# First modulation in the setup: weights by whole input chunks on two engines, against weights by quarters of the outputs, interleaved with the norm and the first projection

## The chip, the cores and the metric

The kernel runs on one core of one Trainium2 chip. The metric is the time of one execution on the device in microseconds; the three runs of the kernel before that are shown lie between 2035.92 and 2038.93 us, with a median of 2038.21 us.

## The reference, cut to what matters

A transformer block of depth 2 is followed by a second block; all of it is float32, with 512 tokens of width 1024. The change lies in the first lines of the first layer:

```python
cond = jax.nn.silu(c)                              # 1024 values
mod = cond @ ada_w[i] + ada_b[i]                   # 1024 x 6144 weights for a layer
sh1, sc1, g1, sh2, sc2, g2 = jnp.split(mod, 6, axis=-1)
h = rms_norm(x, norm_g[i, 0]) * (1 + sc1) + sh1
proj = h @ nsa_w_in                                # the first large product
```

Only `sh1` and `sc1` of layer 0 (2048 of the 6144 outputs, 8.4 MB of weights) are needed before the first product can start; the other parts of `mod` are made later, beside attention and the MLP.

## The kernel before

**Layout.** Activations lie channel-major: a tile of 128 partitions (channels) by 8 chunks by 512 tokens. A product of 1024 x 128 weights (a "unit") is 8 chunks of three TensorE matmuls each, since both operands are split in a high part and a low part: `ah` and `al` for the activations, `wh` and `wl` for the weights. A unit arrives by DMA in one of four slots of `raw`; ScalarE makes `wh` from it (`highs`), GpSimd makes `wl` (`low`, L803), TensorE multiplies, and the slot is free again. Semaphores named in the code set the order; each engine works through its own list.

**Setup.** SyncE issues all transfers in the order of its list. The 16 tiles of `ada0` (128 inputs by 1024 outputs, 512 KB, rows of 4 KB) hold `ada_w` for the shift (tiles 0 to 7) and the scale (8 to 15). The sum over the 1024 inputs is made on two engines. For the scale, TensorE takes tiles 8 to 11 with the weights as the stationary operand and one column of `cond` as the moving one (`scale_part`, 8 matmuls of one column each), and VectorE multiplies and adds tiles 12 to 15. VectorE also adds up all eight tiles of the shift (L1833, 1.3 us each) and TensorE then sums over partitions (`ada`, L1089). Meanwhile ScalarE squares `x` (`squares`), TensorE sums the squares (`square_sums`, L993), ScalarE takes the root, VectorE the reciprocal (`rms`), and TensorE spreads it over the partitions (`root_spread`, L1001).

**Norm and first product.** When scale and shift are there, `norm` makes for each chunk c: `first_place(c)`, the scaled chunk in PSUM (VectorE, L1724); `ah[:, c]`, the sum with the shift (ScalarE, L2600); `al[:, c]`, what is left (VectorE, L1742). `gemm_first` takes the chunks as they come: for each it does the six matmuls with `ah` (L973, L974) for the first three units, then the three with `al` (L978). The fourth unit and all later ones follow in `gemm` (L910 to L912).

```python
for k in range(DC):
    pe.wait_ge(high_made, ...)          # ah of chunk k
    for j in range(3): ... matmul(wh, high), matmul(wl, high)
    pe.wait_ge(*A_READY[name][k])       # al of chunk k
    for j in range(3): ... matmul(wh, low)
    if between: between(k)
```

`between` is not used by the first product before the change.

Of the kernel before, what the change touches and what calls it, by code (L numbers as in the profile page):

```python
# [13 lines left out]
P = 128  # L14
D = 1024
S = 512
# [30 lines left out]
for _name, _count in STAGES:  # L47
# [5 lines left out]
SMALL = (("ones", P), ("ident", P), ("prev", P), ("diag", P), ("cmp_add", SC * P),  # L53
         ("inv", 1), ("cT", DC), ("ada_b", 96), ("norm_g", 64), ("pe", 32), ("b1", 4), ("b2k", 1), ("b2v", HD),
# [3 lines left out]
         ("tri", HD), ("quarter", 4))  # L58
# [194 lines left out]
def build(nc, src, out):  # L253
# [57 lines left out]
    ada0 = at("ada0", w0, [P, 16, 1024])  # L311
    acc0 = at("acc0", w0 + 64, [P, 1024])
    acc1 = at("acc1", 16, [P, 1024])
# [103 lines left out]
    ada_in = [sem(f"ada_in{i}") for i in range(16)]  # L417
    first_in = sem("first_in")
    scale_part_made = sem("scale_part_made")
    scale_sum = sem("scale_sum")  # L420
    shift_made = sem("shift_made")
    cond_done = sem("cond_done")
    ada_first = sem("ada_first")
# [188 lines left out]
    def _(sp):  # L612
        early = slice(COL["inv"][0], COL["cT"][1])
# [68 lines left out]
        for n in (0, 8):  # L682
            sp.dma_start(ada0[:, n], src["ada"][n]).then_inc(ada_in[n], 16)
        for part in (slice(0, early.start), slice(early.stop, SMALL_COLS)):
            sp.dma_start(sm[:, part], src["small"][:, part]).then_inc(small_in, 16)
        for n in (1, 9):
            sp.dma_start(ada0[:, n], src["ada"][n]).then_inc(ada_in[n], 16)
        sp.dma_start(x[:], src["xT"]).then_inc(x_in, 16)
        for n in (10, 2, 11, 3, 12, 13, 14, 15):
            sp.dma_start(ada0[:, n], src["ada"][n]).then_inc(ada_in[n], 16)  # L690
        units(0, 1)
        for n in (4, 5, 6, 7):
            sp.dma_start(ada0[:, n], src["ada"][n]).then_inc(ada_in[n], 16)
        units(1, RING)
        sp.wait_ge(trig_made, 2)
        sp.dma_start(trscr, ang[:, 4:6]).then_inc(trig_kept, 16)

# [3 lines left out]
        units(RING, 10)  # L701
# [193 lines left out]
    def _(pe):  # L895
# [68 lines left out]
        def gemm_first(first, high, low, name, between=None):  # L964

            n = done[0]
            bank_free(n + 2)
            pe.wait_ge(lo_done, first + 3)
            for k in range(DC):
                pe.wait_ge(high_made, DC * NORMS.index(name) + k + 1)  # L970
                for j in range(3):
                    o, slot = ps[:, (n + j) % RING], (first + j) % RING
                    nc.tensor.matmul(o, wh[:, slot, k], high[:, k], start=k == 0, stop=False)  # L973
# [305 lines left out]
        def scale_part(k):  # L1279

            pe.wait_ge(ada_in[8 + k], 16)
            for m in range(8):
                nc.tensor.matmul(ps[:, 7, m:m + 1], ada0[:, 8 + k, m * P:(m + 1) * P], cond[:, k:k + 1],
                                      start=k == 0 and m == 0, stop=False)
        pe.wait_ge(cond_done, 1)
        for k in range(2):
            scale_part(k)
        pe.wait_ge(setup_done, 1)
        square_sums()
        for k in range(2, 4):  # L1290
            scale_part(k)
        root_spread(1)
        pe.wait_ge(scale_part_made, 4)
        for m in range(8):
            mm = nc.tensor.matmul(ps[:, 7, m:m + 1], acc1[:, m * P:(m + 1) * P], small("ones")[:, 0:1],
                                  start=False, stop=m == 7)
        mm.then_inc(scale_sum, 1)
        pe.wait_ge(ada_first, 8)
        ada(ps[:, 6, 0:8], acc0)
        u = FIRST["nsa_in"]  # L1300
        gemm_first(u, ah, al, "nsa_in")
# [31 lines left out]
        w2 = small("w2").rearrange("p (k c d) -> p k c d", k=2, c=2)  # L1333
        pe.wait_ge(h1_made, 2)
# [230 lines left out]
    def _(dve):  # L1565
# [208 lines left out]
        v.memset(eps[:], 1e-6)  # L1774
# [21 lines left out]
        for step in range(4):  # L1796
            angle(0, step)
        angle(1, 0)
        dve.wait_ge(small_in, 32)
        v.tensor_copy(ident_r[:], small("ident"))  # L1800
        v.tensor_copy(mask_r[:, 0], small("prev"))
        v.tensor_copy(mask_r[:, 1], small("diag"))
        v.tensor_scalar(neg_sinks[:], small("sinks"), -1.0, None, ALU.mult).then_inc(setup_done, 1)
# [21 lines left out]
        def so_far(i):  # L1825
            return ps[:, 2 * i:2 * i + 2].rearrange("p b s -> p (b s)")
        dve.wait_ge(cond_done, 1)
        for k in range(8):
            dve.wait_ge(ada_in[k], 16)
            if k == 0:  # L1830
                op = v.tensor_scalar(so_far(0), ada0[:, k], cond[:, 0:1], None, ALU.mult)
            else:
                op = v.scalar_tensor_tensor(out=acc0[:] if k == 7 else so_far(0), in0=ada0[:, k], scalar=cond[:, k:k + 1],  # L1833
                                            in1=so_far(0), op0=ALU.mult, op1=ALU.add)
            op.then_inc(ada_first, 1)
            if k < 3:
                angle(1, k + 1)
            dve.wait_ge(ada_first, k + 1)
            if k != 3:
                continue  # L1840
            for i in range(4):
                dve.wait_ge(ada_in[12 + i], 16)
                w = ada0[:, 12 + i]
                if i == 0:
                    op = v.tensor_scalar(so_far(1), w, cond[:, 4:5], None, ALU.mult)
                else:
                    op = v.scalar_tensor_tensor(out=acc1[:] if i == 3 else so_far(1), in0=w, scalar=cond[:, 4 + i:5 + i],
                                                in1=so_far(1), op0=ALU.mult, op1=ALU.add)
                op.then_inc(scale_part_made, 1)
                dve.wait_ge(scale_part_made, i + 1)  # L1850
            rms(1)

        def first_shift():
            dve.wait_ge(ada_sum, 1)
            ada_read_out(0, ps[:, 6, 0:8])
            v.tensor_copy(coef[:, 0, 1], mod[:, 0:8]).then_inc(shift_made, 1)
        dve.wait_ge(scale_sum, 1)
        link(v.tensor_tensor(ps[:, 7, 8:16], ps[:, 7, 0:8], small("ada_b")[:, 8:16], ALU.add))
        link(v.scalar_tensor_tensor(out=coef[:, 0, 0], in0=ps[:, 7, 8:16], scalar=1.0, in1=small("norm_g")[:, 0:8],
                                    op0=ALU.add, op1=ALU.mult))  # L1860
        norm("nsa_in", x, coef_at(0, 0), coef_at(0, 1), ah, al, root=False, after=first_shift, place=first_place)


# [59 lines left out]
        def attention(plan, early=None):  # L1923
# [54 lines left out]
            def copy(w):  # L1978
                g, kind, j = works[w]
                if kind == "cmp":  # L1980
                    return
                n = plan.nth[w]
                for b, (engine, cols) in enumerate(plan.copies):
                    if engine != "dve":
                        continue
                    dve.wait_ge(p_turned, plan.turn[w][b])
                    if plan.nsa and b == 2 and w in ADA_TURNS:
                        dve.wait_ge(ada_sum, 2 + ADA_TURNS[w])
# [101 lines left out]
        def ada_take(k):  # L2090

            dve.wait_ge(ada_sum, 2 * k + 5)
            turned = ps[:, 6, 2 * P:4 * P].rearrange("p (a f) -> p a f", a=2)[:, :, 0:P:32]
            at0 = 8 * (4 + k)
            link(v.tensor_tensor(mod[:, at0:at0 + 8].rearrange("p (a f) -> p a f", a=2), turned,
                                 small("ada_b")[:, at0:at0 + 8].rearrange("p (a f) -> p a f", a=2), ALU.add))

        def ada_fold(k):
            dve.wait_ge(ada_sum, 2 * k + 4)
# [422 lines left out]
    def _(act):  # L2522
# [21 lines left out]
        def squares(chunk, wait):  # L2544


            for c in range(DC):
                act.wait_ge(*wait)
# [62 lines left out]
        squares(x, (x_in, 16))  # L2611
# [6 lines left out]
        highs(0, RING)  # L2618
        act.wait_ge(shift_made, 1)
        highs_of_norm(ah, coef_at(0, 1))  # L2620
# [11 lines left out]
        def token_highs(kind, half):  # L2632

            act.wait_ge(x2_in[kind], 32)
            if kind:
# [400 lines left out]
```

## Time and profile before

| what | value |
|---|---|
| median of 3 runs | 2038.21 us (2035.92 to 2038.93) |
| the profiled execution | 2035.76 us, span of its instructions 2034.0 us |
| TensorE busy over the span | 1965.2 us (97%) |
| VectorE, GpSimd, ScalarE busy | 56%, 46%, 34% |
| mean granted TensorE clock | 0.993 |
| first matmul of the first product | 44.02 us after the span's start |
| first matmul of the fourth unit | 62.26 us |

The span begins with the first instruction, and times in rows are counted from there. TensorE's busy share is an average: the rest of the span is nearly all in the first 44 us. A time between brackets in a row is idle time of the engine ahead of it, with what ended it. Records of float32 matmuls come in twos, so that 4 matmuls in the code are 8 in the rows; transposes and matmuls of the split operands (`ah`, `wh` and so on) come once.

### The profile page before, as it was taken

The page shows a single profiled execution, that of the slowest core. Times are in us where ns is not written, and L with a number is a line of the kernel's source. Part 1 is how long each engine was busy: PE and PEld are TensorE (multiplying, and loading weights), DVE is VectorE, ACT ScalarE, POOL GpSimd, SP SyncE. Part 2 cuts the span into 40 slices and gives each one's busy share as a digit, 9 for nine tenths or more (in the row PEclk, how much of TensorE's full clock was granted, in tenths as well). Part 3 has the DMA queues.
Part 4 walks back from the last instruction along what each step waited for, and adds up shares of the span by engine and source line. Part 5 has one row for each costly group of instructions (what it writes and reads, how often), then busy time and mean ns, then how long its engine had stood idle before and what let it go on. Part 6 is the DMA issues. An engine that isn't in the chain of part 4 may idle for free.

```text
span 2034.0 us, 27018 instructions
## 1 busy us (share of the span) xinstructions
PE 1965.2 (97%) x10293; PEld 1616.8 (79%) x10293; DVE 1130.7 (56%) x1747; ACT 701.5 (34%) x1225; POOL 942.4 (46%) x552
## 2 busy tenths in 40 slices
PE   6998999999999999999999999999999999999997
PEld 5887776778888887877888888788897788888886
DVE  7575785973645567766322313786463368345163
ACT  3343564432222233554322223342343342222222
POOL 1465554465444445554544444542373345444442
PEclk9999999999999999999999999999999999999999
DMA  7775330646555523621332333222342223323331
GB/s 291 238 217 165 107 112 32 217 147 195 197 185 189 175 73 120 210 89 60 114 94 96 101 94 95 71 74 72 104 138 91 63 73 116 102 94 95 100 95 62
DMA packets 79989, 252.22 MB, mean 124 GB/s; under 512 B 12160, under 2 KB 12672, under 8 KB 79616
## 3 DMA queue, kind: packets, MB, share of 16 engines
q1 hardware_dynamic: 79872, 250.61, 38.2%
q8 instruction: 79, 1.29, 0.3%
q14 instruction: 38, 0.31, 0.0%
HBM read 235.21 MB, written 15.37 MB: 123 GB/s over the span
## 4 chain that ended last, share of the span: by engine, by line
PE 73%; issue 12%; POOL 7%; DVE 5%; ACT 3%; POOLq 0%; DVEq 0%; ACTq 0%
PE ps L910 20%; PE ps L912 20%; PE ps L911 20%; POOL wl L803 5%; PE ps L1196 2%; PE ps L1136 2%; ACT pr L2688 2%; PE ps L1168 1%; PE ps L1473 1%; DVE st L1948 1%; PE ps L1498 1%; POOL al L859 1%; PE ps L978 1%; POOL x L851 1%; PE ps L958 0%
## 5 line engine op out<-in xcount | busy, mean ns | idle before, releaser
L803 POOL TENSOR_TENSOR wl<-raw,wh 128x1024 fp32r<-128x1024 f32 x309 | 768.4, 2492 | 942.6 <-ACT wh L2541 942.4
L2541 ACT CAST wh<-raw 128x1024 fp32r<-128x1024 f32 x309 | 322.4, 1050 | 897.5 <-PE ps L912 832.6
L910 PE MATMUL ps<-ah,wh 128*128 128x512 f32 x904 | 357.7, 396 | 1.3 <-DVE pair L1878 1.3
L911 PE MATMUL ps<-ah,wl 128*128 128x512 f32 x904 | 352.4, 390 | 0.0
L912 PE MATMUL ps<-al,wh 128*128 128x512 f32 x904 | 352.2, 390 | 0.0
L910 PE MATMUL ps<-hh,wh 128*128 128x512 f32 x688 | 268.8, 391 | 2.0 <-DVE hl L2489 2.0
L911 PE MATMUL ps<-hh,wl 128*128 128x512 f32 x688 | 267.8, 389 | 0.0
L912 PE MATMUL ps<-hl,wh 128*128 128x512 f32 x688 | 267.7, 389 | 0.0
L910 PEld LDWEIGHTS ps<-ah,wh 128*128 128x128 f32 x904 | 170.2, 188 | 40.0 <-issue 3.1
L911 PEld LDWEIGHTS ps<-ah,wl 128*128 128x128 f32 x904 | 170.0, 188 | 36.4 <-issue 1.8
L912 PEld LDWEIGHTS ps<-al,wh 128*128 128x128 f32 x904 | 170.0, 188 | 35.9
L910 PEld LDWEIGHTS ps<-hh,wh 128*128 128x128 f32 x688 | 129.1, 188 | 30.6 <-DVE hl L2489 3.3
L912 PEld LDWEIGHTS ps<-hl,wh 128*128 128x128 f32 x688 | 129.1, 188 | 27.0
L911 PEld LDWEIGHTS ps<-hh,wl 128*128 128x128 f32 x688 | 129.1, 188 | 26.6
L910 PE MATMUL ps<-fh,wh 128*128 128x512 f32 x328 | 127.6, 389 | 0.0
L911 PE MATMUL ps<-fh,wl 128*128 128x512 f32 x328 | 127.6, 389 | 0.0
L912 PE MATMUL ps<-fl,wh 128*128 128x512 f32 x328 | 127.6, 389 | 0.0
L2688 ACT ACTIVATE pr<-ps,st 128x512 f32<-128x512 f32 (+1 forms) x192 | 94.1, 504 | 55.0 <-DVE st L1948 45.0
L2110 DVE TENSOR_SCALAR rs<-ps 128x512 f32<-128x512 f32 x64 | 44.2, 690 | 114.6 <-PE ps L912 109.6
L822 POOL TENSOR_SCALAR pr<-pr,st,gates 128x512 f32<-128x512 f32 (+3 forms) x128 | 81.1, 648 | 55.7 <-DVE st L1976 55.5
L1136 PE MATMUL ps<-ks,qs 128*128 128x256 f32 (+3 forms) x384 | 86.9, 332 | 5.9 <-ACT pr L2688 3.8
L2123 DVE TENSOR_TENSOR y<-ps,y 128x512 f32<-128x512 f32 x32 | 22.1, 691 | 125.7 <-PE ps L912 125.7
(402 smaller groups left out, 3261.4 us busy)
## 6 DMA issues: line engine op xcount, KB each, us to landing
raw<-in_units SPq DMA_DIRECT2D x309, 512.0 KB, 3.5
ada_mlp<-in_ada SPq DMA_DIRECT2D x64, 512.0 KB, 3.5
ada<-in_ada SPq DMA_DIRECT2D x16, 512.0 KB, 15.7
qs<-qscr SPq DMA_DIRECT2D x32, 256.0 KB, 3.3
ada_in<-in_ada SPq DMA_DIRECT2D x16, 512.0 KB, 3.7
ks<-kscr SPq DMA_DIRECT2D x24, 256.0 KB, 4.4
x<-in_xT SPq DMA_DIRECT2D x1, 2048.0 KB, 14.1
qscr<-rot_h SPq DMA_DIRECT2D x16, 128.0 KB, 2.4
```

Of the source, the lines that this page charges most:

```text
L803: nc.gpsimd.tensor_tensor(wl[:, slot], raw[:, slot], wh[:, slot].bitcast(F32), ALU.subtract).then_inc(lo_done, 1)
L822: op = nc.gpsimd.tensor_scalar(o, o, st[:, 2, n % 4, i:i + 1], gates[:, i, c:c + 1], ALU.mult, ALU.mult)
L851: nc.gpsimd.tensor_tensor(x[:, c], y[:, c], x[:, c], ALU.add).then_inc(x_new_pool, 1)
L910: nc.tensor.matmul(out_ap, wh[:, slot, k], high[:, k0 + k], start=first and k == 0, stop=False)
L911: nc.tensor.matmul(out_ap, wl[:, slot, k], high[:, k0 + k], start=False, stop=False)
L912: mm = nc.tensor.matmul(out_ap, wh[:, slot, k], low[:, k0 + k], start=False, stop=last and k == ks - 1)
L1136: nc.tensor.matmul(o, qs[:, Q_SLOT[j], i * P:(i + 1) * P], ks[:, slot, part, k0 * P:k1 * P], start=part == 0, stop=False)
L1196: mm = nc.tensor.matmul(ps[HD * h:HD * h + HD, bank, q[0] * P:(q[-1] + 1) * P], vv[:, kind, kb, col_v:col_v + HD], pt[:, n[h] % 4, place[k ...
L2110: link(v.tensor_scalar(rs[:, k % 2], b, 0.0, None, ALU.max))
L2123: v.tensor_tensor(y[:, c], bank(), y[:, c], ALU.add).then_inc(evac, 1)
L2541: a.copy(wh[:, slot], raw[:, slot]).then_inc(hi_done, 1)
L2688: a.activation(pr[:, n % 3, b * S + col:b * S + col + width], ps[:, plan.s_bank(w, b), col:col + width], ACT.Exp, bias=shift[:, i:i + 1], ...
```

## The change

The weights of the first modulation come in four quarters of 256 outputs each for the scale and for the shift (one DMA of 1 MB each, rows of 1 KB), as `ada0[:, q, w]` with w = 1 for the scale. For a quarter, `condition(q)` makes the sum over inputs on TensorE alone: `cond`, repeated over 32 columns, is the stationary operand, the weights are the moving one, in four column groups at once; 16 float32 matmuls of 256 columns. The sums lie in rows of PSUM bank 6; ScalarE copies them (`keep_rows`), TensorE turns them (`turn_rows`, four 128 x 128 transposes), VectorE adds the four parts and the bias and makes the gain (`first_coefs`). A quarter has the coefficients of two chunks; `first_norm` makes these two and goes on to the next quarter.

`gemm_first` now has `between=next_rows`: behind chunk 0, 2 and 4 stands `condition` of the next quarter, behind chunk 1, 3 and 5 its `turn_rows`. The first three units are also waited for one by one. VectorE's share of the sums is gone; four small copies (`ident_r`, the masks) go behind the norm. SyncE's list is in a new order, and the fourth unit and most of the table `small` come behind the quarters.

```diff
-        for n in (0, 8):
-            sp.dma_start(ada0[:, n], src["ada"][n]).then_inc(ada_in[n], 16)
...
+            for w in (1, 0):
+                sp.dma_start(ada0[:, q, w], src["ada"][DC * w:DC * w + DC, :, 256 * q:256 * q + 256].rearrange("k p m -> p k m")
+                             ).then_inc(ada_in[2 * q + w], 16)
...
+        units(0, 2)
+        ada_load_first(0)
+        units(2, 3)
+        for q in range(1, 4):
+            ada_load_first(q)
+        units(3, RING)
...
+        def condition(q):
+
+            for w in (1, 0):
+                pe.wait_ge(ada_in[2 * q + w], 16)
+                if q and w:
+                    pe.wait_ge(rows_read, q)
+                for r in range(2):
+                    for j in range(4):
+                        k = 4 * r + j
+                        mm = nc.tensor.matmul(ps[32 * j:32 * j + 32, 6, 256 * w:256 * w + 256],
+                                              cond[:, k:k + 1].to_broadcast([P, 32]), ada0[:, q, w, k],
+                                              start=r == 0, stop=r == 1)
+            mm.then_inc(rows_made, 1)
+
+        def turn_rows(q):
+
+            pe.wait_ge(rows_kept, q + 1)
+            for i in range(4):
+                mm = nc.tensor.transpose(ps[:, 6, i * P:(i + 1) * P], rows[:, q % 2, i * P:(i + 1) * P], small("ident"))
+            mm.then_inc(rows_turned, 1)
...
+        condition(0)
+        turn_rows(0)
         root_spread(1)
...
-        gemm_first(u, ah, al, "nsa_in")
+        gemm_first(u, ah, al, "nsa_in", between=next_rows, one_by_one=True)
...
+            dve.wait_ge(rows_turned, q + 1)
+            turned = ps[:, 6].rearrange("p (w c f) -> p w c f", w=2, c=2)[:, :, :, 0:P:32]
+            v.tensor_reduce(part(mod[:, 0:16]), turned, X, ALU.add).then_inc(rows_read, 1)
+            dve.wait_ge(rows_read, q + 1)
+            v.tensor_tensor(part(mod[:, 0:16]), part(mod[:, 0:16]), part(small("ada_b")[:, 0:16]), ALU.add).then_inc(shift_made, 1)
+            dve.wait_ge(shift_made, q + 1)
+            link(v.scalar_tensor_tensor(out=coef[:, 0, 0, 2 * q:2 * q + 2], in0=mod[:, 8 + 2 * q:10 + 2 * q], scalar=1.0,
+                                        in1=small("norm_g")[:, 2 * q:2 * q + 2], op0=ALU.add, op1=ALU.mult))
...
+        keep_rows(0)
+        highs(2, 3)
+        for q in range(4):
+            act.wait_ge(shift_made, q + 1)
+            for c in (2 * q, 2 * q + 1):
+                act.wait_ge(t_made, c + 1)
+                a.activation(ah[:, c], first_place(c), ACT.Identity, bias=mod[:, c:c + 1]).then_inc(high_made, 1)
+            if q < 3:
+                keep_rows(q + 1)
+        normed[0] += 1
+        highs(3, RING)
```

SyncE's list at the start of the kernel, before (a row is one DMA or a run of alike ones; `sm` is the table `small`, `ada_76` is `ada0`, `raw` a unit):

```order
L614 DMA sm<-in_small 128x9
L615 DMA pos_i<-in_pos 128x512
L683 DMA ada_76<-in_ada 128x1024 x2
L685 DMA sm<-in_small 128x1024
L685 DMA sm<-in_small 128x1656
L687 DMA ada_76<-in_ada 128x1024 x2
L688 DMA x<-in_xT 128x4096
L690 DMA ada_76<-in_ada 128x1024 x8
L622 DMA raw<-in_units 128x1024
L693 DMA ada_76<-in_ada 128x1024 x4
L622 DMA raw<-in_units 128x1024 x3
```

The same place after the change:

```order
L616 DMA sm<-in_small 128x685
L617 DMA pos_i<-in_pos 128x512
L690 DMA x<-in_xT 128x2048
L691 DMA x<-in_xT 128x2048
L624 DMA raw<-in_units 128x1024 x2
L687 DMA ada_76<-in_ada 128x8x256 x2
L624 DMA raw<-in_units 128x1024
L687 DMA ada_76<-in_ada 128x8x256 x6
L624 DMA raw<-in_units 128x1024
L698 DMA sm<-in_small 128x2004
```

`x` has moved ahead of the modulation's weights, two units too, and the weights are eight transfers of 1 MB instead of sixteen of half that.

TensorE's list from the first chunk of the first product on, before (nine matmuls a chunk, the next chunk right behind):

```order
L973 MATMUL ps<-ah,wh 128x512 [waits high_made,lo_done]
L974 MATMUL ps<-ah,wl 128x512
L973 MATMUL ps<-ah,wh 128x512
L974 MATMUL ps<-ah,wl 128x512
L973 MATMUL ps<-ah,wh 128x512
L974 MATMUL ps<-ah,wl 128x512
L978 MATMUL ps<-al,wh 128x512 [waits a_ready]
L978 MATMUL ps<-al,wh 128x512 x2
L973 MATMUL ps<-ah,wh 128x512 [waits high_made]
```

And after the change, from the end of chunk 0 to the start of chunk 2:

```order
L986 MATMUL ps<-al,wh 128x512 x2
L1296 MATMUL ps<-ada_76,cond 32x256 [waits rows_read,ada_in3]
L1296 MATMUL ps<-ada_76,cond 32x256 x7
L1296 MATMUL ps<-ada_76,cond 32x256 [waits ada_in2]
L1296 MATMUL ps<-ada_76,cond 32x256 x7
L981 MATMUL ps<-ah,wh 128x512 [waits high_made]
...
L986 MATMUL ps<-al,wh 128x512 [waits a_ready]
L986 MATMUL ps<-al,wh 128x512 x2
L1305 MATMUL ps<-sm,rows 128x128 [waits rows_kept]
L1305 MATMUL ps<-sm,rows 128x128 x3
L981 MATMUL ps<-ah,wh 128x512 [waits high_made]
```

The condition of the next quarter now stands between two chunks, and the transposes stand directly ahead of the chunk whose `high_made` needs what is made from them.

## Rows read from the trace of the kernel before

**Rows 1.** Busy time by stretch: PE, PEld, DVE, ACT, POOL, PEclk, DMA share, GB/s.

```profile
60.00:70.00 10.00, 10.00 (x46) 8.28 (x45) 7.63 (x8) 4.00 (x4) 6.80 (x3) 1.00 0.18 58
70.00:80.00 10.00, 10.00 (x46) 8.29 (x45) 1.30 (x3) 2.10 (x2) 5.98 (x4) 1.00 0.89 266
```

**Rows 2.** Timeline of TensorE in the setup: start us, us, line, names, shape, count.

```profile
32.14 2.06 PE L1001 MATMUL ps<-rs,sm 128*128 128x128 f32 x8
...
44.02 0.76 PE L973 MATMUL ps<-ah,wh 128*128 128x512 f32 x1 [2.88 <-ACT ah L2600]
44.59 0.63 PE L974 MATMUL ps<-ah,wl 128*128 128x512 f32 x1
...
47.94 0.40 PE L973 MATMUL ps<-ah,wh 128*128 128x512 f32 x1
...
62.26 0.39 PE L910 MATMUL ps<-ah,wh 128*128 128x512 f32 x1
```

**Rows 3.** Timeline of VectorE ahead of the first product.

```profile
37.55 0.17 DVE L1858 TENSOR_TENSOR ps<-ps,sm 128x8 f32<-128x8 f32 x1
37.76 0.17 DVE L1859 SCALAR_TENSOR_TENSOR coef<-ps,sm 128x8 f32<-128x8 f32 x1
37.96 1.42 DVE L1724 SCALAR_TENSOR_TENSOR ps<-x,coef,ps 128x512 f32<-128x512 f32 x2
41.18 0.17 DVE L1807 TENSOR_TENSOR mod<-ps,sm 128x8 f32<-128x8 f32 x1 [1.80 <-PE ps L1089]
41.38 1.78 DVE L1856 COPY coef<-mod 128x8 f32<-128x8 f32 x1
43.08 0.74 DVE L1724 SCALAR_TENSOR_TENSOR ps<-x,coef,ps 128x512 f32<-128x512 f32 x1
```

**Rows 4.** Timeline of ScalarE in the setup.

```profile
19.03 1.15 ACT L2551 ACTIVATE sq<-x 128x512 f32<-128x512 f32 x2 [14.96 <-DMA x<-in_xT]
...
30.95 1.04 ACT L2541 CAST wh<-raw 128x1024 fp32r<-128x1024 f32 x1 [3.45 <-DMA raw<-in_units]
...
45.49 0.69 ACT L2600 ACTIVATE ah<-ps,coef 128x512 fp32r<-128x512 f32 x1 [0.45 <-DVE ps L1724]
```

**Rows 5.** DMA queues, from 20 to 36 us: packets, MB, share of 16 engines.

```profile
q1 hardware_dynamic: 1793, 6.54, 102.3%
```

**Rows 6.** The same from 181 to 184 us, where pieces are small.

```profile
q1 hardware_dynamic: 1346, 0.20, 38.6%
```

**Rows 7.** Timeline of TensorE where small float32 matmuls stand between large ones.

```profile
394.31 0.40 PE L912 MATMUL ps<-al,wh 128*128 128x512 f32 x1
394.54 0.38 PE L1246 MATMUL ps<-sm,tt 128*128 128x128 f32 x2
394.86 0.43 PE L993 MATMUL ps<-tt,sm 128*32 128x128 f32 x8
395.10 0.62 PE L993 MATMUL ps<-zw,sm 128*32 128x128 f32 x16
```

**Rows 8.** ScalarE's copies of a PSUM bank, line 2707: ns min/median/max.

```profile
L2707 ACT COPY pt<-ps x48: 478/587/643, 189.5 to 892.3; 128x512 f32<-128x512 f32 x32, 128x384 f32<-128x384 f32 x16
```

**Rows 9.** GpSimd's timeline from 38 to 46 us.

```profile
38.47 6.98 POOL L803 TENSOR_TENSOR wl<-raw,wh 128x1024 fp32r<-128x1024 f32 x3 [4.05 <-ACT wh L2541]
```

**Rows 10.** VectorE's copy of line 1820, alike to that of line 1856.

```profile
L1820 DVE COPY coef<-mod x3: 171/171/171, 351.5 to 725.2; 128x8 f32<-128x8 f32 x3
```

**Rows 11.** TensorE's timeline at two pauses in attention.

```profile
194.65 3.60 PE L1121 MATMUL ps<-kcs,qs 128*128 128x64 f32 x16 [2.27 <-ACT pr L2688]
...
277.32 1.95 PE L1121 MATMUL ps<-kcs,qs 128*128 128x64 f32 x16 [0.99 <-ACT pr L2688]
```

**Rows 12.** Busy time by stretch at the same places; columns as in rows 1.

```profile
195.00:201.00 6.00, 6.00 (x28) 5.34 (x29) 3.15 (x7) 0.00 (x0) 3.52 (x6) 0.50 0.57 176
202.00:206.00 4.00, 4.00 (x34) 3.27 (x31) 3.73 (x9) 2.05 (x5) 1.05 (x1) 1.00 0.41 131
280.00:283.00 3.00, 3.00 (x10) 1.07 (x10) 2.90 (x6) 0.18 (x1) 1.98 (x3) 0.50 0.53 175
```

More of the change, by code:

```diff
@@ L612, in _ @@
     def _(sp):
-        early = slice(COL["inv"][0], COL["cT"][1])
+        early = slice(0, COL["quarter"][1])
         sp.dma_start(sm[:, early], src["small"][:, early]).then_inc(first_in, 16)
@@ L680, in ada_load_mlp, with ada_load_first @@
             sp.dma_start(ada_mlp[:, n % RING], src["ada"][16 + ADA_NSA + n]).then_inc(adc_in[n % RING], 16)
-        for n in (0, 8):
-            sp.dma_start(ada0[:, n], src["ada"][n]).then_inc(ada_in[n], 16)
[L684 to L694, printed above, removed]
+        def ada_load_first(q):
+            for w in (1, 0):
+                sp.dma_start(ada0[:, q, w], src["ada"][DC * w:DC * w + DC, :, 256 * q:256 * q + 256].rearrange("k p m -> p k m")
+                             ).then_inc(ada_in[2 * q + w], 16)
+        sp.dma_start(x[:, 0:4], src["xT"][:, 0:4]).then_inc(x_half, 16)
+        sp.dma_start(x[:, 4:8], src["xT"][:, 4:8]).then_inc(x_in, 16)
+        units(0, 2)
[4 more added lines that the diff above has]
+        units(3, RING)
+        sp.dma_start(sm[:, early.stop:], src["small"][:, early.stop:]).then_inc(small_in, 16)
         sp.wait_ge(trig_made, 2)
         sp.dma_start(trscr, ang[:, 4:6]).then_inc(trig_kept, 16)
+        units(RING, 6)
         sp.wait_ge(trig_kept, 16)
@@ L962, in gemm_pairs, with gemm_first @@
                 done[0] += tokens // P // 2
-        def gemm_first(first, high, low, name, between=None):
+        def gemm_first(first, high, low, name, between=None, one_by_one=False):
             n = done[0]
             bank_free(n + 2)
-            pe.wait_ge(lo_done, first + 3)
+            if not one_by_one:
+                pe.wait_ge(lo_done, first + 3)
             for k in range(DC):
@@ L972, in gemm_first @@
                     o, slot = ps[:, (n + j) % RING], (first + j) % RING
+                    if one_by_one and k == 0:
+                        pe.wait_ge(lo_done, first + j + 1)
                     nc.tensor.matmul(o, wh[:, slot, k], high[:, k], start=k == 0, stop=False)
@@ L1277, in mlp, with next_rows @@
                 u += 8
[L1279 to L1284, printed above, removed]
-        pe.wait_ge(cond_done, 1)
[L1286 to L1291, printed above, removed]
-        root_spread(1)
[L1293 to L1299, printed above, removed]
+        def condition(q):
[15 more added lines that the diff above has]
+            mm.then_inc(rows_turned, 1)
+        def next_rows(k):
+            q = k // 2 + 1
+            if q < 4 and k % 2:
+                turn_rows(q)
+            elif q < 4:
+                condition(q)
+        pe.wait_ge(first_in, 32)
+        square_sums()
+        pe.wait_ge(cond_done, 1)
+        condition(0)
+        turn_rows(0)
+        root_spread(1)
         u = FIRST["nsa_in"]
-        gemm_first(u, ah, al, "nsa_in")
+        gemm_first(u, ah, al, "nsa_in", between=next_rows, one_by_one=True)
         gemm(u + 3, RING - 3, ah, al)
@@ L1795, in _ @@
         link(v.tensor_scalar(ang[:, 1], ang[:, 0], small("inv"), None, ALU.mult))
[L1796 to L1803, printed above, removed]
+        for step in range(8):
+            angle(step // 4, step % 4)
+        rms(1)
         def ada_read_out(part, sums):
@@ L1861, in _, with first_coefs, part @@
-        norm("nsa_in", x, coef_at(0, 0), coef_at(0, 1), ah, al, root=False, after=first_shift, place=first_place)
+        def first_coefs(q):
+            def part(t):
+                return t.rearrange("p (w c) -> p w c", w=2)[:, :, 2 * q:2 * q + 2]
+            dve.wait_ge(rows_turned, q + 1)
[6 more added lines that the diff above has]
+                                        in1=small("norm_g")[:, 2 * q:2 * q + 2], op0=ALU.add, op1=ALU.mult))
@@ L1864, in _ @@
+        first_norm()
+        dve.wait_ge(small_in, 16)
+        v.tensor_copy(ident_r[:], small("ident"))
+        v.tensor_copy(mask_r[:, 0], small("prev"))
+        v.tensor_copy(mask_r[:, 1], small("diag"))
+        v.tensor_scalar(neg_sinks[:], small("sinks"), -1.0, None, ALU.mult).then_inc(masks_made, 1)
         rots = [0]
@@ L2542, in highs, with squares @@
             over_units(act, first, min(last, UNITS), high)
-        def squares(chunk, wait):
+        def squares(chunk):
             for c in range(DC):
-                act.wait_ge(*wait)
+                act.wait_ge(x_half if c < 4 else x_in, 16)
                 if c >= 2:
@@ L2610, in _ @@
         act.wait_ge(setup_done, 1)
-        squares(x, (x_in, 16))
+        squares(x)
+        highs(0, 2)
         act.wait_ge(ang_done, 2)
```

91 lines of the change are left out of this document (38 added, 53 removed).

## The prediction

> **What bounds the kernel now.** I read the table by stretches first. From 60 us on TensorE is busy 10.00 of every 10 us [rows 1], and the page has it at 97% over the span. The setup is the place where it is not: the first matmul of the first product starts at 44.02 us, and the fourth unit starts at 62.26 us [rows 2]. From the fourth unit on nothing but TensorE's own list is waited for in these rows, so what the change does to the time is, one for one, what it does to that 62.26. The question is only when the first three units' 72 matmuls are done.
>
> The timelines then tell what the 44 us are made of. `x` lands just before 19.03, where ScalarE's squares begin [rows 4]: up to it and with it 5.83 MB were issued (4.6 KB and 0.26 MB of tables and positions, four tiles of 0.524 MB, 1.37 MB of `small`, 2.10 MB of `x`). VectorE is the last to know the scale (37.76) and the shift (41.18), then loses 1.78 us to a copy of eight columns [rows 3], which takes 0.17 us in three other places [rows 10]; GpSimd was in its 2.3 us instructions then [rows 9]. So a VectorE instruction that works in SBUF alone can wait for GpSimd.
>
> **Start of the product after the change.** The bytes up to and with quarter 0 are 5.86 MB: 0.35 of `small`, 0.26, `x` 2.10, two units 1.05, the quarter 2.10. That is what stood up to `x` before, so at the old packet price the quarter lands at 19.0. But its pieces are 1 KB, where the weights came in 4 KB rows. No row shows 1 KB pieces. Two rows bound them: 1793 packets in 16 us at 102.3% of 16 engines are 146 ns for 3.65 KB [rows 5]; 1346 packets in 3 us at 38.6% are 13.8 ns for 149 bytes [rows 6]. On the line between them 1 KB takes 47 ns, so 16 engines move 349 GB/s against 410: a quarter takes 6.0 us, not 5.1. I take the line, hence 19.9; no loss at all would be 19.0.
>
> The Trainium skill ("DMA: Bandwidth & Descriptors", Specifications) states that pieces from 512 bytes up go at the full rate. By it the start would be 0.9 us earlier; no row here decides it.
>
> Then a chain on four engines, in order:
> - The second half of `condition(0)`. Its 16 matmuls are 32 records of 256 columns. Between the two groups of line 993 eight records of 128 columns take 0.24 us [rows 7], 0.03 each; 32 of twice the columns make 1.9, with the fixed part of a group 2.0. Before its first dense stretch TensorE runs at the lower level (44.02 to 47.94: nine matmuls in 3.92 us, 0.44 each, where the other 63 take 14.32 up to 62.26, 0.227 each [rows 2]; 1.2 and 2.4 GHz), so half of the condition costs 1.9: 21.8.
> - ScalarE's copy of the bank, 0.59 [rows 8]: 22.4. By then its own list (squares, two casts of 1.05, sines, root) should be done: `x` comes some 7 us earlier than before.
> - Four transposes: two and the step to the next take 0.32 [rows 7]; four with the tail 0.6, at the lower level 1.2: 23.6.
> - `root_spread` stands behind them on TensorE, 2.06 [rows 2]: 25.7. Meanwhile ScalarE casts the third unit and GpSimd subtracts, 1.05 and 2.3 us from 22.4 on, to 25.8, and the bias' addition, SBUF alone, may wait for that as the copy did. Both say 25.8.
> - Gain 0.2, scaling 0.74 [rows 3], `ah` 0.69 [rows 4], hops 0.25: the first matmul at **27.7**, which is 16.3 earlier than 44.02. Bounds: 26.8 without the 1 KB price, 29.7 with 2 us more for condition, copies and hops.
>
> **Inside the product.** Before, the 72 matmuls followed each other with nothing between. Now TensorE's list has three conditions and three turns between the chunks, and it works in order.
> - 72 matmuls at 0.227: 16.3 us.
> - Three conditions, 2.0 each at the upper level: 6.0. Their weights are no wait: quarters land 6 us apart, at about 27, 33 and 39 with the third unit between, and TensorE comes to them at 31 or later, and then every 9 us.
> - Three turns. ScalarE's copy hides under the chunk ahead (0.6 against 2.0; behind it in ScalarE's list stand only the casts that wait for the turn anyway). But behind the transposes nothing is left to do until the next chunk's `ah`: transposes 0.6 and weight load 0.2, three small VectorE instructions at 0.2 (start to start at 37.55, 37.76, 37.96 [rows 3]), scaling 0.75, `ah` 0.69, hops 0.2; less the 0.23 of an ordinary step this is 2.8 us, three times: 8.4. What waits in that time is TensorE and everything behind it. SyncE waits for the eighth scaled chunk with the rotary table and units 6 to 9 behind it; that is some 4 us ahead of the end of the product, and these units are first asked for behind the product.
> - The clock. The first stretch is at the lower level as before (nine matmuls, 0.21 more each): 2.0. In attention TensorE fell to a granted 0.50 (1.2 GHz) after a pause of 2.27 us behind transposes, and again after 0.99 us followed by matmuls of 64 columns [rows 11, 12]. The new pauses are 2.2 us behind transposes, three times, with dense chunks around them. A fall costs half of the time that TensorE works at the lower level, and the rows have 3 us of it for the second and 6 us for the first: 1.5 to 3.0. I take 2.7 in all, one or two falls; bounds 0, and 4.5 for three of the shorter kind.
> - The fourth unit is now cast behind the last `ah`: 1.05 and 2.35, beside chunk 6 and 7's 4.1: 0.2 exposed.
>
> **Sum.** 27.7 + 16.3 + 6.0 + 8.4 + 2.0 + 2.7 + 0.2 = 63.3, against 62.26: **+1.0 us**. All that the early start gains is given back inside the product. The profiled execution (2035.76, 1.8 beyond its span) would become 2036.8; it lies 2.4 below the median of the runs shown, so against that median **2039.2**. From 0.2% (4.1 us) up the measurement tells it from no change, so this is no change.
>
> VectorE's removed sums (1.3 us each) were its longest work here, but after the change it is bounded by what comes from the others. The copies behind the norm (0.2 each) lie in VectorE's idle time until the first unit is done; without that cover they would cost 0.7.
>
> **Rivals.**
> *The pauses are cheaper.* For a gain above 4.1 us the product must be done by 58.1, that is, what is put between its matmuls must cost 14.1 rather than the 19.1 (6.0 + 8.4 + 2.0 + 2.7) at the same start. If the clock never falls in it and the small instructions and hops take 1.5 a turn instead of 2.8, it is 27.7 + 16.3 + 6.0 + 4.5 + 1.6 + 0.2 = 56.3, a gain of 6: 2032. Against it: each of these instructions has a row. Without falls alone it is 60.6, 1.7 faster, which counts as no change.
> *The pieces of 1 KB are slow* (the other side). From 233 GB/s down a quarter takes more than TensorE's 9 us a quarter and each one is waited for; already the start is late. At 200 GB/s quarter 0 lands 5.4 later than with no loss, the start is at 32.2 and the end, with 1 to 2 us of waits for later quarters, near 69: +7, 2045. For it: no row shows strided pieces of this size from HBM; against it: the 149-byte packets show how little a packet costs.
> *The product runs at the lower level.* The Trainium skill ("TensorE: Matmul & The Clock Gate", HAM oscillation — how this bites in real kernels) has a kernel where waits between bursts of matmuls send the clock back each time, so that every burst starts slow. In this kernel's rows that would be: 72 matmuls at 0.43 (31), three conditions at 3.8 (11.4), three turns at 3.4 (10.2), together 27.7 + 52.6 + 0.2 = 80.5: +18, 2056; with half of the product so, +9, 2047. For it: the fall at 194 us after one pause like these [rows 11, 12]. Against it: in the product before, the level rose behind nine dense matmuls [rows 2], and between two pauses there are eighteen and a condition.
> *It does not do what it says.* Where quarters are in long before they are asked for, nothing is overlapped but the start; that is in the sum already.
>
> **Chances.** No change as summed, from -3 to +4: 0.68. Cheaper pauses: 0.08. Slow pieces: 0.12. Lower level for half of the product or more: 0.12. Faster 0.08, within 0.2% 0.68, slower 0.24. The range for eight in ten: from the sum with early start and no falls (26.8 + 16.3 + 6.0 + 8.4 + 1.6 + 0.2 = 59.3, -3.0), and a little below for hops, 2034.5, up into the two slow cases, 2046.
>
> **What the trace will show.** Right: the first matmul of the product near 27.7, the last of its first three units near 63; three pauses of about 2.2 us on TensorE ended by ScalarE's `ah`, none ended by a DMA; the condition 2.0 us at the upper level. DMA from 14 to 38 us below 410 GB/s at full share. Wrong: pauses ended by `ada`'s DMA (slow pieces), matmuls 0.43 apart behind chunk 2 (clock), or pauses of 1 us.

## The result, and the profile after

Over 20 runs of each kernel on one chip the changed kernel takes 2039.17 us (2035.05 to 2041.71) and the kernel before 2035.78 us. The ratio is 1.0014, 95% interval 1.0008 to 1.0020, or 1.6 to 4.1 us slower. That is the forecast "no change" (within 0.2%), near its upper edge; on this chip the small loss is clear of noise. On two more chips, with the same two kernels, the ratio was 1.0001 (0.9992 to 1.0011) and 1.0005 (0.9996 to 1.0014), and there it is not. That the median falls on the forecast 2039.2 is partly luck. The forecast was +1.0 us on top of a median of three runs, 2038.21, which was 2.4 us above that of twenty. That the profiled execution falls on 2036.8 is partly luck too: its start came 0.4 later than forecast and its product took 0.8 less.

The profiled execution takes 2036.83 us, its span is 2034.6. These are TensorE's rows that answer to [rows 2] (start us, us, line, names, shape, count, and in brackets the idle time ahead with what ended it):

```profile
20.32 1.94 PE L1296 MATMUL ps<-ada,cond 128*32 128x256 f32 x16 [0.98 <-DMA ada<-in_ada]
22.96 1.11 PE L1305 MATMUL ps<-sm,rows 128*128 128x128 f32 x4 [0.71 <-ACT rows L2638]
23.87 1.91 PE L1009 MATMUL ps<-rs,sm 128*128 128x128 f32 x8
28.11 0.50 PE L981 MATMUL ps<-ah,wh 128*128 128x512 f32 x1 [2.33 <-ACT ah L2645]
...
30.39 1.93 PE L1296 MATMUL ps<-ada,cond 128*32 128x256 f32 x32
32.26 0.50 PE L981 MATMUL ps<-ah,wh 128*128 128x512 f32 x1
...
34.45 0.60 PE L1305 MATMUL ps<-sm,rows 128*128 128x128 f32 x4
37.27 0.50 PE L981 MATMUL ps<-ah,wh 128*128 128x512 f32 x1 [2.23 <-ACT ah L2645]
...
46.45 0.52 PE L981 MATMUL ps<-ah,wh 128*128 128x512 f32 x1 [2.23 <-ACT ah L2645]
...
50.28 1.93 PE L1296 MATMUL ps<-ada,cond 128*32 128x256 f32 x32
...
57.19 0.80 PE L981 MATMUL ps<-ah,wh 128*128 128x512 f32 x1 [2.23 <-ACT ah L2645]
...
62.90 0.39 PE L915 MATMUL ps<-ah,wh 128*128 128x512 f32 x1
```

The product starts at 28.11 instead of 44.02, and the fourth unit starts at 62.90 instead of 62.26. A start 15.9 us earlier has become an end 0.6 us later. Behind it lie 2034.6 - 62.90 = 1971.7 us, as before (2034.0 - 62.26 = 1971.7), so in these two profiles the whole difference is in the product. One thing said ahead of the prediction is not so: that TensorE's idle time is nearly all in the first 44 us. Of 68.8 us before the change 16.7 are there, and 52.1 lie behind:

```profile
44.00:2034.00 1990.00, 1937.86 (x10125) 1592.70 (x10125) 1100.34 (x1704) 687.57 (x1205) 934.34 (x545) 0.99 0.37 119
```

After the change 51.1 us of idle time lie behind the product, so it is nearly the same in both and bears little on this comparison. From 28 to 63 us TensorE waits for one thing alone, once ahead of the first chunk and in three pauses behind the turns; this is its whole table of waits there (us in total, times, longest):

```profile
PE ps L981 <- ACT ah L2645: 9.0, 4, 2.3
```

By stretches, with the columns of [rows 1], the granted clock falls to 0.50 twice, behind the second and the third pause:

```profile
28.00:46.00 18.00, 13.87 (x108) 9.31 (x108) 6.38 (x14) 3.42 (x7) 0.00 (x0) 1.00 0.99 352
46.80:50.20 3.40, 3.40 (x9) 2.30 (x7) 1.04 (x2) 0.20 (x1) 0.00 (x0) 0.50 0.00 0
...
57.20:60.40 3.20, 3.20 (x8) 2.52 (x9) 3.20 (x6) 1.47 (x2) 1.66 (x1) 0.50 0.67 233
```

VectorE's rows for the first two quarters answer to [rows 3]; the row of GpSimd behind them, to [rows 9]:

```profile
24.12 0.18 DVE L1848 TENSOR_REDUCE mod<-ps 128x4 f32<-128x16 f32 x1 [3.66 <-PE ps L1305]
24.33 1.97 DVE L1850 TENSOR_TENSOR mod<-mod,sm 128x4 f32<-128x4 f32 x1
...
35.29 0.17 DVE L1850 TENSOR_TENSOR mod<-mod,sm 128x4 f32<-128x4 f32 x1
...
23.93 2.34 POOL L808 TENSOR_TENSOR wl<-raw,wh 128x1024 fp32r<-128x1024 f32 x1 [3.53 <-ACT wh L2557]
```

The same addition of four columns takes 1.97 us while GpSimd works and 0.17 when it does not. The DMA, from 22 to 34 us, where pieces of 1 KB are nearly all (packets and rate; then the queue as in [rows 5]):

```profile
DMA packets 4134, 4.18 MB, mean 349 GB/s; under 512 B 64, under 2 KB 4133, under 8 KB 4133
...
q1 hardware_dynamic: 4133, 4.17, 109.3%
```

### The profile page after: what moved, and what is told of

It is laid out like the page before. It is cut to its first block, busy times and chain, and to the rows that moved or that the text cites. A ratio compares the mean times of both kernels' runs of the same rounds, so it can differ in the third digit from the quotient of the medians.

```text
span 2034.6 us, 27103 instructions
## 1 busy us (share of the span) xinstructions
PE 1960.0 (96%) x10341; PEld 1605.0 (79%) x10341; DVE 1117.5 (55%) x1743; ACT 703.3 (35%) x1229; POOL 944.0 (46%) x552
## 4 chain that ended last, share of the span: by engine, by line
PE 73%; issue 12%; POOL 7%; DVE 5%; ACT 3%; POOLq 0%; DVEq 0%; ACTq 0%
PE ps L915 20%; PE ps L917 20%; PE ps L916 20%; POOL wl L808 5%; PE ps L1204 2%; PE ps L1144 2%; ACT pr L2718 2%; PE ps L1176 1%; DVE st L1964 1%; PE ps L1495 1%; PE ps L1520 1%; POOL al L864 1%; PE ps L986 1%; POOL x L856 1%; PE ps L963 0%
```

## The experiments

All times are compared with the kernel before, run on the same chip. The edits are against the changed kernel. **Theory**: the early start is given back by the three pauses behind the turns, by the clock falls that follow them, and by the conditions on TensorE's path. **Rivals**: the quarters' DMA is the limit; the loss lies behind the product; multiplying under the fetch is worth the earlier start.

**The changed kernel again, on two more chips.**

> The changed kernel, unaltered, for a second profile on a chip shared with the next three. Theory (the clock inside the first product decides the rest of the difference): the fourth unit starts at 61 to 65 us, with two or three stretches of granted 0.50 between 28 and 62 us, 1.7 to 1.9 us of loss each; three pauses of 2.2 us ended by ah; ratio to before 1.0008 to 1.002. Rival (the loss lies behind the product): the fourth unit at 62.3 or earlier and the time still 2 us or more above before.

> The changed kernel, unaltered, on one more chip, since its two ratios so far differ (1.0014 and 1.0001). Theory (the product ends 0.6 to 1.8 us later than before, and its start and the number of clock falls in it vary between executions): ratio between 1.0000 and 1.0015, fourth unit at 62.5 to 64.5 with two to four stretches of granted 0.50. Rival (a loss behind the product that the profiles do not show): ratio above 1.002.

First matmul and fourth unit of the first:

```profile
25.89 0.50 PE L981 MATMUL ps<-ah,wh 128*128 128x512 f32 x1 [2.33 <-ACT ah L2645]
...
63.69 0.39 PE L915 MATMUL ps<-ah,wh 128*128 128x512 f32 x1
```

And of the second:

```profile
27.06 0.80 PE L981 MATMUL ps<-ah,wh 128*128 128x512 f32 x1 [2.33 <-ACT ah L2645]
...
65.90 0.39 PE L915 MATMUL ps<-ah,wh 128*128 128x512 f32 x1
```

The ratio of the second, 1.0005, is as the theory has it; that of the first, 1.0001, is below the 1.0008 to 1.002 that I expected, so the loss seen on the first chip is not found again there. The fourth unit of the second, 65.90, is 1.4 later than I expected. The spans are 2035.6 and 2037.7, so 1971.9 and 1971.8 lie behind the product: the rival that the loss is there has no support in any of the three profiles. The product takes 34.8, 37.8 and 38.8 us in the three, with the same instructions and the same three pauses. What differs is the clock. In the execution with 37.8 four stretches are at 0.50, from 27.0, 37.3, 47.5 and 57.8 us on, where I expected two or three; each costs 1.5 to 1.6 us, not 1.7 to 1.9. One of them:

```profile
37.30:40.60 3.30, 3.30 (x12) 1.95 (x14) 0.70 (x2) 0.00 (x0) 0.00 (x0) 0.50 1.04 424
```

In the execution with 38.8 three stretches are at 0.50, from 39.5, 49.8 and 60.0 us on, one behind each pause. Its first chunk is at the lower level as well, though the record of the granted clock reads 1.00 there: its matmuls are 0.42 apart.

```profile
27.65 0.63 PE L982 MATMUL ps<-ah,wl 128*128 128x512 f32 x1
28.07 0.63 PE L981 MATMUL ps<-ah,wh 128*128 128x512 f32 x1
...
27.00:32.60 5.60, 5.54 (x25) 3.55 (x29) 1.41 (x2) 0.60 (x2) 0.00 (x0) 1.00 1.10 348
```

So what the clock costs is read from the steps between matmuls, and the granted clock alone can miss a slow first chunk.

**Each turn one chunk earlier.**

```diff
         root_spread(1)
+        condition(1)
...
-            q = k // 2 + 1
+            q = (k + 3) // 2
             if q < 4 and k % 2:
-                turn_rows(q)
-            elif q < 4:
-                condition(q)
+                condition(q)
+            elif k < 5:
+                turn_rows(k // 2 + 1)
```

> condition(1) stands ahead of chunk 0, each turn behind the even chunk, each later condition behind the odd one, so that the coefficients of a quarter are made under a chunk and a condition. Theory (the pauses behind the turns, and the clock falls that follow them, are what the product loses): first chunk still at 28.1, then 72 matmuls 16.3, two conditions 3.8, three turns 1.8, one rest of a pause 0.6, clock 0 to 2: fourth unit at 50.6 to 52.6, 10 to 12 us earlier than in the changed kernel; about 2027 us, ratio to before 0.995 to 0.997. Rival 1 (the quarters' DMA is the limit behind the pauses): TensorE waits for ada at condition 1 and 2, the fourth unit is no earlier than 57, ratio 0.998 or more. Rival 2 (what follows the product is not ready earlier): the fourth unit near 52, but new waits for raw, wl or trig behind it, and less than half of it shows in the time.

The ratio is 0.9948 (0.9933 to 0.9963), 2024.81 us against 2037.84: faster than both kernels, and a little more than expected. The first chunk starts at 29.07, not at the expected 28.1, since the condition ahead of it waits for quarter 1. TensorE's rows, with one of the three turns:

```profile
28.07 1.07 PE L1296 MATMUL ps<-ada,cond 128*32 128x256 f32 x16 [0.70 <-DMA ada<-in_ada]
29.07 0.50 PE L981 MATMUL ps<-ah,wh 128*128 128x512 f32 x1
...
31.25 0.60 PE L1305 MATMUL ps<-sm,rows 128*128 128x128 f32 x4
31.60 0.48 PE L981 MATMUL ps<-ah,wh 128*128 128x512 f32 x1
...
51.60 0.40 PE L915 MATMUL ps<-ah,wh 128*128 128x512 f32 x1
```

And its stretch from the first chunk to the fourth unit, columns as before:

```profile
29.00:51.60 22.60, 22.45 (x152) 16.40 (x149) 12.93 (x26) 6.77 (x11) 2.48 (x1) 1.00 0.86 311
```

The three 2.2 us pauses are gone, the clock stays at 1.00, and the fourth unit starts 11.3 us earlier than in the changed kernel. The only wait for the DMA is 0.70 us, so the quarters' landing is no limit behind the pauses (rival 1). The span is 12.6 shorter (2022.0), so the gain is not lost behind the product (rival 2). What lies behind it does vary a little: 1970.4 us here, 1972.8 in the second profile of this kernel, 1971.7 to 1971.9 in the changed kernel's three.

**The same kernel, a second profile.**

> early_turn unaltered, a second profile: theory as for early_turn (fourth unit 50 to 52, no stretch of granted 0.50 between the second condition and the fourth unit), rival: falls of the clock in the product in this execution, fourth unit at 53 or later.

```profile
52.13 0.40 PE L915 MATMUL ps<-ah,wh 128*128 128x512 f32 x1
...
30.00:52.10 22.10, 21.94 (x148) 15.96 (x147) 12.67 (x25) 6.43 (x11) 2.49 (x1) 1.00 0.87 313
```

The fourth unit starts at 52.13, just above the 50 to 52 expected and below the rival's 53, and the clock does not fall between the second condition and it; the span is 2024.9. It is one execution.

**Only the condition earlier.**

```diff
         root_spread(1)
+        condition(1)
...
-            elif q < 4:
+            elif 1 < q < 4:
                 condition(q)
```

> Only condition(1) moves, from behind chunk 0 to ahead of it; the turns and the other two conditions stay where the change has them. Theory (early_turn's gain is 6.7 of pauses, 3.6 of clock falls and 1.9 of this condition, less a start about 1 us later): only the 1.9 is got here, less the later start; three pauses of 2.2 us stay, fourth unit at 61 to 63, ratio to before 0.9985 to 1.0005. Rival (TensorE's order around the first chunk is what gained, by its clock or by the earlier weights): fourth unit at 57 or earlier, ratio 0.9975 or less.

The ratio is 0.9993 (0.9984 to 1.0002), as the theory has it. In the profile:

```profile
29.80 0.80 PE L981 MATMUL ps<-ah,wh 128*128 128x512 f32 x1
...
37.89 0.50 PE L981 MATMUL ps<-ah,wh 128*128 128x512 f32 x1 [2.23 <-ACT ah L2646]
...
65.08 0.39 PE L915 MATMUL ps<-ah,wh 128*128 128x512 f32 x1
```

The pauses stay, and the fourth unit at 65.08 misses my 61 to 63: the start is later than I allowed for (29.80), and the clock fell four times in this execution, from 28.6, 38.8, 49.0 and 59.3 us on. What early_turn gained is thus not the condition's place alone.

**The pauses filled.**

```diff
                 turn_rows(q)
+                pe.wait_ge(rows_read, q + 1)
+                for _ in range(7):
+                    nc.tensor.matmul(ps[:, 6], wh[:, 0, 0], ah[:, 0], start=True, stop=True)
```

> Behind each turn, once VectorE has read it, TensorE does seven matmuls of 128x512 into the bank that was read, whose results nobody uses: 1.6 of the 2.2 us of each pause are filled, and nothing else is moved. Theory (the falls of the clock come from the pauses): no stretch of granted 0.50 between 30 us and the fourth unit; the two chunks that took 3.8 us take 2.05; fourth unit at 59 to 59.8, ratio to before 0.9990 to 1.0005, and less spread of the time than the changed kernel. Rival (the falls come from the conditions or transposes, or have nothing to do with the pauses): they stay, fourth unit at 62.5 to 64.5, ratio as the changed kernel.

One turn, the matmuls nobody uses (L1315 in this kernel), the chunk that waits for `ah`; then the fourth unit:

```profile
34.38 0.60 PE L1305 MATMUL ps<-sm,rows 128*128 128x128 f32 x4
35.25 1.88 PE L1315 MATMUL ps<-ah,wh 128*128 128x512 f32 x7 [0.27 <-DVE mod L1851]
37.22 0.50 PE L981 MATMUL ps<-ah,wh 128*128 128x512 f32 x1
...
59.75 0.40 PE L915 MATMUL ps<-ah,wh 128*128 128x512 f32 x1
```

And its stretch:

```profile
30.00:59.70 29.70, 28.66 (x194) 19.45 (x193) 12.67 (x25) 6.72 (x11) 2.49 (x1) 1.00 0.61 220
```

The distance from turn to chunk is the same 2.84 us, but the clock holds at 1.00, and the fourth unit is at 59.75 with a start at 26.41. The product takes 33.3, where it took 34.8 to 38.8. The six profiles with these pauses unfilled (the changed kernel's three, the one with only the condition earlier, and the two further down with larger pieces and with GpSimd waiting) have two to four stretches at 0.50 in the product; this one has none, and by the steps between its matmuls only its first chunk is slow. The conditions and the transposes are all still there, so TensorE standing still in the pauses is what the clock falls for. This is one profile. The median of the runs, 2034.56 us against 2037.99 for the changed kernel on the same chip, points the same way. The ratio, 0.9992 (0.9983 to 1.0001), is as expected. The spread of the time was not smaller: 5.9 us between the lowest and the highest, against 6.8 for the unaltered kernel beside it, which is too near to tell.

**All conditions first, nothing between the chunks.**

```diff
         root_spread(1)
+        for q in range(1, 4):
+            condition(q)
+            turn_rows(q)
...
-        gemm_first(u, ah, al, "nsa_in", between=next_rows, one_by_one=True)
+        gemm_first(u, ah, al, "nsa_in", one_by_one=True)
```

> All four conditions and turns ahead of the first chunk, nothing between the chunks. Theory (interleaved as written, the product gains nothing from an early start, since each pause and condition is put on its path): chunk 0 only at 40 to 41 (the last quarter lands at 37.3, then a condition, a copy, a turn), then 16.3 without a pause and 2 of low clock: fourth unit at 58.5 to 60, 3 to 4 us earlier than in the changed kernel; ratio to before 0.998 to 1.000. Rival (multiplying under the fetch is worth what the start is earlier, 12 us, less the conditions): fourth unit at 66 or later, ratio 1.003 or more.

```profile
39.16 1.93 PE L1296 MATMUL ps<-ada,cond 128*32 128x256 f32 x16 [0.76 <-DMA ada<-in_ada]
...
42.56 0.78 PE L981 MATMUL ps<-ah,wh 128*128 128x512 f32 x1
...
59.94 0.39 PE L915 MATMUL ps<-ah,wh 128*128 128x512 f32 x1
```

The ratio is 0.9987 (0.9978 to 0.9996). The product starts 14.5 us later than in the changed kernel's profile, and ends 3.0 us earlier. The start is 1.6 later than the end of what I expected, in part since the last condition ran at the lower level (1.93 for its half). Multiplying between the quarters, in the order that the change has, is worth less than nothing; norming while they are fetched is kept here.

**The same bytes in larger pieces.**

```diff
-                sp.dma_start(ada0[:, q, w], src["ada"][DC * w:DC * w + DC, :, 256 * q:256 * q + 256].rearrange("k p m -> p k m")
-                             ).then_inc(ada_in[2 * q + w], 16)
+                sp.dma_start(ada0[:, q, w].rearrange("p (a k) m -> p a (k m)", a=2),
+                             src["ada"][DC * w + 2 * q:DC * w + 2 * q + 2].rearrange("a p m -> p a m")).then_inc(ada_in[2 * q + w], 16)
```

> The eight transfers of the first modulation keep their bytes and places in SBUF, but take pieces of 4 KB in HBM (two whole rows of a tile) where the changed kernel takes eight pieces of 1 KB; so the weights are not those of the quarter, and the output is not the reference's. Theory (the pieces of 1 KB cost 47 to 51 ns where a quarter of a 4 KB piece costs 40): from 22 to 34 us 400 GB/s or more in place of 349, a quarter lands every 5.1 us in place of 6.0, the last one 4 us earlier; the first chunk about 1 us earlier, and the product hardly moved by the rest, since TensorE waits for no quarter behind the first: ratio within 0.002 of the changed kernel's. Rival (pieces of 512 bytes and more all go at one rate, and 349 has another reason, as the stride or the SBUF side): 349 stays, nothing moves.

From 22 to 34 us, and TensorE's second wait for quarter 0:

```profile
DMA packets 1274, 4.91 MB, mean 409 GB/s; under 512 B 78, under 2 KB 78, under 8 KB 1273
```

```profile
19.54 1.94 PE L1296 MATMUL ps<-ada,cond 128*32 128x256 f32 x16 [0.54 <-DMA ada<-in_ada]
```

409 GB/s in place of 349: the pieces of 1 KB are the reason, together with their stride in HBM, which went with them; which of the two it is, no run here tells apart. The time does not move (ratio 1.0007, 0.9997 to 1.0016; the fourth unit starts at 63.52), since only the start, 27.34, hangs on it.

**GpSimd out of the way of the first gain.**

`gain_made` is a new semaphore that VectorE raises behind each gain.

```diff
-        over_units(pool, 0, FIRST["nsa_out"] + RING, low)
+        low(0, 0)
+        low(1, 1)
+        pool.wait_ge(gain_made, 1)
+        low(2, 2)
+        low(3, 3)
+        over_units(pool, RING, FIRST["nsa_out"] + RING, low)
...
-            link(v.scalar_tensor_tensor(out=coef[:, 0, 0, 2 * q:2 * q + 2], in0=mod[:, 8 + 2 * q:10 + 2 * q], scalar=1.0,
...
+                                   in1=small("norm_g")[:, 2 * q:2 * q + 2], op0=ALU.add, op1=ALU.mult).then_inc(gain_made, 1)
+            dve.wait_ge(gain_made, q + 1)
```

> GpSimd's subtraction of the third unit waits until VectorE has made the first gain, and nothing else is moved. Theory (VectorE's addition in SBUF alone takes 1.97 instead of 0.17 since GpSimd works then): the addition of line 1851 takes 0.17 to 0.2, the first chunk starts 1.8 us earlier as measured from the end of the transposes (5.0 us before, now 3.2), with up to 0.7 of it lost again to the third unit's wl; product 1 to 1.8 us shorter. Rival (the 1.97 belongs to the first use of the instruction or of its operand): it stays at 1.97.

VectorE, then GpSimd, then TensorE in this kernel (L1856 is the addition, L1872 the scaling, L1015 `root_spread`):

```profile
24.83 0.16 DVE L1856 TENSOR_TENSOR mod<-mod,sm 128x4 f32<-128x4 f32 x1
...
26.42 1.41 DVE L1872 SCALAR_TENSOR_TENSOR ps<-x,coef,ps 128x512 f32<-128x512 f32 x2 [1.23 <-PE ps L1015]
...
25.27 2.34 POOL L809 TENSOR_TENSOR wl<-raw,wh 128x1024 fp32r<-128x1024 f32 x1 [4.22 <-DVE coef L1858]
...
28.01 0.79 PE L987 MATMUL ps<-ah,wh 128*128 128x512 f32 x1 [1.72 <-ACT ah L2652]
```

The addition takes 0.16, so the theory of its cause holds. But of the 1.8 us the first chunk gains 0.6 (28.01 is 4.54 behind the start of the transposes, 23.47, where it was 5.15; my 5.0 was this distance, and not one from their end), and my expectation of 1.8 was wrong: `root_spread` is late next. Nor is the product shorter, as I expected: its first chunk is at the lower level in this execution, and the fourth unit starts at 64.08. The ratio is 1.0007 (0.9998 to 1.0017).

**Both together.**

> The two changes early_turn and pool_waits together. Theory (with condition 1 ahead of chunk 0 TensorE's wait there is for the DMA of quarter 1, and the gain made earlier is hidden by it): VectorE's addition short, the first chunk at 28.5 to 29.1 as in early_turn, fourth unit at 51 to 52, ratio 0.994 to 0.996. Rival (the start is still VectorE's): first chunk at 27.3, fourth unit at 49.5 to 50.3, ratio 0.993 to 0.995.

The ratio is 0.9948 (0.9929 to 0.9967), the same as early_turn alone:

```profile
26.07 2.94 PE L1302 MATMUL ps<-ada,cond 128*32 128x256 f32 x32
28.93 0.50 PE L987 MATMUL ps<-ah,wh 128*128 128x512 f32 x1
...
51.50 0.39 PE L921 MATMUL ps<-ah,wh 128*128 128x512 f32 x1
```

VectorE's addition takes 0.16 here too, but the gain made earlier is hidden: behind the second condition (L1302), which needs quarter 1, the chunk starts no earlier than 28.93.

## Why the prediction was right

**The start.** Forecast 27.7 with quarter 0 landed at 19.9, so 7.8 us of chain behind it. Measured: 28.11 with TensorE's wait ending at 20.32, which is 7.79; in the two repetitions 25.89 - 18.10 and 27.06 - 19.27, again 7.79. The sum of the chain was right to the tenth; its parts, counted from that landing, a little less: the transposes start at 2.64 (forecast 2.5), `root_spread` ends at 5.46 (5.8), VectorE's addition behind GpSimd at 5.98 (5.9). The addition ends last, and pool_waits shows how near `root_spread` lies behind it: of the addition's 1.8 us only 0.6 come out. The 1 KB price was right as a rate: forecast 349 GB/s from the line between two packet sizes, measured 349. That it fits so well is partly luck: a packet took 51 ns (4133 in 12 us at 109.3% of 16 engines) where the line gave 47, and the share above 100% makes up for it. The Trainium skill ("DMA: Bandwidth & Descriptors", Specifications) gives the full rate from 512 bytes up; here strided 1 KB pieces run at 349 and 4 KB pieces at 409 GB/s, and the measurement decides.

**Inside the product.** From 28.11 to 62.90 are 34.8 us, forecast 63.3 - 27.7 = 35.6. By terms:

| term | forecast | profile after |
|---|---|---|
| three conditions | 6.0 | 5.6 (30.39 to 32.26, and alike) |
| three turns with their pauses | 8.4 | 8.5 (34.45 to 37.27, and alike) |
| 72 matmuls at the upper level | 16.3 | 17.6 |
| clock | 2.0 + 2.7 | 3.1 |
| fourth unit | 0.2 | 0 |

The clock's 3.1 are two chunks, from 46.45 to 50.28 and from 57.19 to 60.86, against some 2.2 for the others. The 17.6 are what is left: a chunk that follows a condition or a turn takes 2.2 to 2.3 us instead of 2.05, because its first matmul's step is 0.34 instead of 0.227 (28.11 to 28.45 is one); I had left that out. It was covered by the first stretch at the lower level, which the sum has and this execution does not: here the level rose before the first chunk. That the two cancel is luck. (The prediction's low cases count that first stretch as 1.6, its sum as 2.0; the rows give nine times 0.21, 1.9. The 0.4 moves no range and no rival.)

**The clock** is the term that was mis-sized as a fixed number. Against 31.7 us without it (34.8 less 3.1), it costs 3.1, 6.1 and 7.1 in the three profiles. I took 4.7, and as bounds 2.0 to 6.5; the last is above them. By parts: the first stretch, forecast 2.0, costs nothing, 1.6 and 2.6; the falls behind the pauses, forecast 2.7 for one or two of them, cost 3.1, 4.5 and 4.5 for two, three and three. The start varies too, 25.9 to 28.1, because quarter 0 lands earlier or later; with both, the product ends at 62.9, 63.7 and 65.9. Whether this is also why the ratios of the three chips differ is not shown. Their order is another, their intervals overlap, and the medians of the kernel before (2035.78, 2037.84, 2038.21) differ more than those of the changed one (2039.17, 2037.99, 2039.24).

**The rivals.** Cheaper pauses did not happen: a turn costs 2.82 to 2.84. Slow pieces did not happen: no wait behind the first chunk ends on a DMA. The product at the lower level happened in part. The granted clock over 28.0 to 62.9 us was 0.90 in the first profile and 0.82 in the first repetition. The rule of the Trainium skill ("TensorE: Matmul & The Clock Gate", HAM oscillation — how this bites in real kernels), that waits between bursts send the clock back, agrees with fill_pauses: with the pauses filled the clock is at 1.00 from 30.0 to 59.7 us. The waits in the page's example are longer, some 3 to 5 us, and every one of them is followed by a slow burst; here 2.23 us were enough, but not each time. Half of the product or more at the lower level was reached in no profile. "All that the early start gains is given back inside the product" is what early_turn and all_first show from both sides: the one keeps the start and takes out the pauses, the other gives up the start and has nothing between the chunks, and both end earlier than the change.

## What to carry to other kernels

An earlier start is worth only what the engine that sets the end does with it: here 15.9 us went into three conditions, three waits for a chain over VectorE and ScalarE, and the lower clock behind these waits. When a step's result comes back to the waiting engine through others (turn, three small instructions, scaling, cast: 2.8 us), put the step one piece of work earlier in that engine's list, so that the next piece lies over the chain. These few lines of order made the difference between 1.0001 and 0.9948 on the same chip.

## What was not expected of the hardware

Two pauses of equal length (2.23 us) in one execution ended differently: behind the first of the changed kernel's profile the granted clock stayed at 1.00, behind the second and third it was 0.50. In the six profiles with these pauses unfilled the second and the third were followed by a fall every time, the first in three of six (the two repetitions and the kernel with only the condition earlier). What decides it for the first is open.

VectorE's addition of four columns, both of whose inputs lie in SBUF, ended with GpSimd's subtraction: 24.33 + 1.97 is 26.30, and 23.93 + 2.34 is 26.27. The sum over columns just ahead of it (24.12), which reads PSUM, took 0.18 beside the same subtraction. The Trainium skill ("SBUF — State Buffer", Who interferes with whom) states that a VectorE instruction with two inputs in SBUF contends with a GpSimd instruction that reads SBUF. These rows agree, and so does the addition's 0.16 in pool_waits.

It also stays open why quarter 0 lands at 18.1 us in one execution and at 20.3 in another of the same kernel; ScalarE's squares, which wait for `x`, start 2 us apart as well (7.05 and 9.10).
